# Spreading RMSNorm row factors over the partitions: products with diagonal matrices, or a transposition and a way through DRAM

### Which function is being tuned?

```python
def rmsnorm(x, g):
    return x * rsqrt(mean(x * x, axis=-1) + EPS) * g      # one factor per token (row)

u  = rmsnorm(x, g_pre) @ w_in         # x: 1024 tokens x 1024
kv = rmsnorm(mem, g_mem) @ w_mem_kv   # mem: 256 tokens x 1024
# u is split into the mLSTM part (q_m, k_m, v_m, gates i, f, o_m, z_m),
# the stick-breaking part (q_s, k_s, v_s, z_s) and the memory attention (q_c, z_c);
# kv is split into k_c, v_c
a_s = stick_breaking(q_s, k_s, v_s)          # 4 heads x 64, causal
a_c = softmax(q_c @ k_c.T / 8) @ v_c         # 4 heads x 64, 256 keys
a_m = mlstm_chunkwise(conv_silu(q_m), conv_silu(k_m), v_m, i, f)   # 4 heads x 128
out = x + rmsnorm(concat(gated a_m, a_s, a_c) @ w_out, g_post)
```

### What does the change do?

The diagonal matrices, the products with ones and the two copies out of PSUM go. TensorE transposes the factors (8 columns, later 2), ScalarE copies the turned rows to SBUF and stores them in a DRAM buffer (`rows`), and then reads them back from there with a DMA that gives the row to all 128 partitions. Both DMAs are started by ScalarE. The load of mem's rows waits for the first four squares and no longer for the products. Apart from that, one transposition of the stick-breaking part, `sb_turn(1, 1)`, goes ahead of eight products of `values(4)`, and on VectorE its copy `sb_turned(1, 1)` goes ahead of `sb_scan(2)`.

```diff
@@ SyncE
-            sp.wait_ge(bc_done, 1)
+            sp.wait_ge(sq_act, 4)
+            sp.wait_ge(sq_dve, 4)
             natural(4)
@@ TensorE
-            def spread_factors(tiles, b):
-                for first in range(tiles.start, tiles.stop, 4):
-                    some = slice(first, min(first + 4, tiles.stop))
-                    for part in range(2):
-                        last = pe.matmul(bank(b + (first - tiles.start) // 4, P * (some.stop - first)), ones_r[:, :],
-                                         diag[part][:, some, :], start=(part == 0), stop=(part == 1))
-                last.then_inc(bc_done, 1)
+            def turn_factors(first, n):
+                pe.transpose(bank(6, P, 0, n), rsx[:, first:first + n], ident[:, :]).then_inc(rows_turned, 1)
             for t in range(NT):
                 tokens(f"v_s{t}", "v_s", t)
-                if t == 5:
-                    pe.wait_ge(diag_ready, 2)
-                    spread_factors(slice(0, NT), 6)
+                if t == 4:
+                    pe.wait_ge(factors_ready, 1)
+                    turn_factors(0, NT)
...
             pe.wait_ge(lf_ready, 1)
-            pe.wait_ge(bc_ready, 1)
...
             tokens("mem_v1", "mem_v", 1)
+            pe.wait_ge(factors_ready, 2)
+            pe.wait_ge(rows_ready, 1)
+            turn_factors(NT, 2)
...
-            pe.wait_ge(diag_ready, 4)
-            pe.wait_ge(bank_free[4], 2)
-            spread_factors(slice(NT, NT + 2), 4)
...
             values(4, 0, KT)
             sb_turn(1, 0)
             sb_scores(2)
-            values(4, KT, LOW)
             sb_turn(1, 1)
-            values(4, LOW)
+            values(4, KT)
             sb_values(0)
@@ ScalarE
+            def rows_to_memory(tile, first, n):
+                done = 1 if first == 0 else 2
+                act.wait_ge(rows_turned, done)
+                func(tile[:, :], bank(6, P, 0, n), ACT.Copy).then_inc(rows_ready, 1)
+                act.wait_ge(rows_ready, done)
+                act.dma_start(rows[first:first + n, :], tile[:, :]).then_inc(s_rows, 16)
+            def from_memory(tile, first, n, landed, done):
+                act.wait_ge(s_rows, 16 * done)
+                act.dma_start(tile[:, :], bass.AP(rows.tensor, first, [[0, P], [1, n]])).then_inc(landed, 16)
             high("mem_k")
-            act.wait_ge(bc_done, 1)
-            func(rs_bc[:, :], ps[:, 6 * HALF:8 * HALF], ACT.Copy).then_inc(bc_ready, 1)
+            rows_to_memory(x_rows, 0, NT)
             act.wait_ge(s_mt, 16)
             for k in range(KT):
                 func(mt[:, 0, k, :], m_raw[:, k, :], ACT.Copy, ...).then_inc(hi_done, 1)
+            from_memory(rs_bc, 0, S, s_rs_bc, 1)
             high("mem_v")
...
                 copy_group(f"mem_v{n}", v_c[:, n, :], NM, kc_copied, n + 3)
+            rows_to_memory(mem_rows, NT, 2)
...
             for h in range(H - 1):
                 high_keys(h)
+            from_memory(rm_bc, S, NM, s_rm_bc, 2)
             high("v_m1")
-            act.wait_ge(bc_done, 2)
-            func(rm_bc[:, :], bank(4, NM), ACT.Copy).then_inc(bc_ready, 1)
@@ VectorE
-            dve.wait_ge(consts_ready, 1)
-            dve.tensor_copy(ones_r[:, :], ones[:, :])
-            def diagonals(tiles):
-                ...
             dve.wait_ge(factors_ready, 1)
-            diagonals(slice(0, NT))
             for t in range(4):
                 values_out(t)
...
             dve.wait_ge(ks_copied, 4)
-            dve.wait_ge(bc_ready, 1)
+            dve.wait_ge(s_rs_bc, 16)
             dve.tensor_tensor(k_s[:, :, :], k_s[:, :, :], rs_bc[:, :].unsqueeze(1).broadcast_to([P, 2, S]), ALU.mult
...
             low("q_c")
-            dve.wait_ge(factors_ready, 2)
-            diagonals(slice(NT, NT + 2))
...
             low("v_m1")
-            dve.wait_ge(bc_ready, 2)
+            dve.wait_ge(s_rm_bc, 16)
...
             conv_scale("q", 1)
+            sb_turned(1, 1)
             sb_scan(2)
-            sb_turned(1, 1)
             sb_share(2)
```

More of the change, by code:

```diff
@@ L112, in hybrid_block @@
 def hybrid_block(nc, x, x_t, gate_in, mem, mem_t, params, w_in, w_keys, w_gate, w_mem, w_out, g_head,
-                 g_post, out):
+                 g_post, out, rows):
     with ExitStack() as ctx:
@@ L181, in hybrid_block @@
         pc, pc_t = (place(q2, name, [P, S]) for name in ("pc", "pc_t"))
-        diag = [place(q3, f"diag_{part}", [P, NT + 2, P], F32R) for part in ("hi", "lo")]
-        ones_r = place(q3, "ones_r", [P, P], F32R)
+        q3 = again(r_b, 4 * S * 4)
         rm_bc = place(q3, "rm_bc", [P, NM])
+        x_rows, mem_rows = place(q3, "x_rows", [NT, P]), place(q3, "mem_rows", [2, P])
         bhi = place(again(r_b), "bhi", [P, KT, PW], F32R)
@@ L245, in hybrid_block @@
         mdiag = place(q, "mdiag", [H, H])
-        rs_hi, rs_lo = place(q, "rs_hi", [P, NT + 2], F32R), place(q, "rs_lo", [P, NT + 2])
         r_sq = dict(r_c, base=r_c["at"])
@@ L291, in hybrid_block @@
         ident_ready, consts_ready = sem("ident_ready"), sem("consts_ready")
-        sq_act, sq_dve, factors_ready, diag_ready, bc_done, bc_ready = (sem(n) for n in (
-            "sq_act", "sq_dve", "factors_ready", "diag_ready", "bc_done", "bc_ready"))
+        sq_act, sq_dve, factors_ready, rows_turned, rows_ready, s_rows, s_rs_bc, s_rm_bc = (sem(n) for n in (
+            "sq_act", "sq_dve", "factors_ready", "rows_turned", "rows_ready", "s_rows", "s_rs_bc", "s_rm_bc"))
         wk_hi, wk_lo, hi_done, lo_done = (sem(n) for n in ("wk_hi", "wk_lo", "hi_done", "lo_done"))
@@ L664, in _ @@
             tokens_pair("q_sc", "q_s", "q_c", OWN, LOW)
-            pe.wait_ge(diag_ready, 4)
-            pe.wait_ge(bank_free[4], 2)
-            spread_factors(slice(NT, NT + 2), 4)
             pe.wait_ge(mrow_ready, 1)
+            pe.wait_ge(rows_ready, 2)
             pe.matmul(bank(6, H), ones[0:H, :], mdiag[:, :], start=True, stop=True)
@@ L679, in _ @@
             pe.wait_ge(qt_ready, 1)
-            pe.wait_ge(bc_ready, 2)
+            pe.wait_ge(bank_free[4], 2)
             pe.wait_ge(bank_free[5], 2)
@@ L1680 @@
     args.append(nc.dram_tensor("out", (P, D), f32, kind="ExternalOutput").ap())
-    hybrid_block(nc, *args)
+    rows = nc.dram_tensor("rows", (NT + 2, P), f32).ap()
+    hybrid_block(nc, *args, rows)
     r = run_bass_kernel_spmd(nc, maps, core_ids=list(range(NCORES)))
```

### What does the profiler show before the change?

One profiled execution on the slowest core, in us unless ns is written; L12 is line 12 of the kernel. 1 busy time (PEld: TensorE's weight loads), 2 busy tenths in 40 slices (PEclk: granted clock), 3 DMA queues, 4 the chain that ended last, 5 costly groups with the idle time before them and its releaser, 6 DMA issues.

```text
span 244.4 us, 3568 instructions; the slowest of 8 cores (237.9 to 244.4 us)
## 1 busy us (share of the span) xinstructions
PE 230.4 (94%) x1445; PEld 203.6 (83%) x1445; DVE 170.7 (70%) x266; ACT 120.1 (49%) x167; POOL 2.9 (1%) x19
## 2 busy tenths in 40 slices
PE   7899999999899999999899998799999999999791
PEld 7678889999897998788688896689888889999681
DVE  0657552789896982568799800789998999789723
ACT  2657371486639719731732420645436555571322
POOL 4000000000000000000000000000000000000000
PEclk9999999998869999999999999999999999999997
DMA  5999849999504532003104119952236402924002
GB/s 118 322 328 324 272 146 241 324 318 339 205 13 172 206 86 46 0 0 113 62 0 131 44 21 324 223 206 78 94 121 225 172 0 20 381 118 174 0 0 86
DMA packets 12143, 36.99 MB, mean 151 GB/s; under 512 B 1248, under 2 KB 6368, under 8 KB 9824
## 3 DMA queue, kind: packets, MB, share of 16 engines
q1 hardware_dynamic: 11696, 36.48, 46.0%
q10 hardware_dynamic: 432, 0.29, 0.5%
HBM read 35.20 MB, written 0.52 MB: 146 GB/s over the span
## 4 chain that ended last, share of the span: by engine, by line
PE 59%; DVE 15%; DMA 12%; SPq 7%; ACT 4%; issue 2%; DVEq 0%; ACTq 0%
PE ps L532 42%; DMA nat<-in_x 8%; SPq L413 3%; DMA wraw<-in_w_in 3%; PE ps L896 3%; DVE wlo L1255 3%; PE ps L827 2%; SPq L394 2%; PE ps L766 2%; PE ps L770 1%; PE ps L741 1%; DVE mt L1302 1%; DVE v_s L1291 1%; PE ps L820 1%; ACT k_s L925 1%
## 5 line engine op out<-in xcount | busy, mean ns | idle before, releaser
L532 PE MATMUL ps<-whi,ht 128*128 128x256 f32 (+1 forms) x240 | 45.2, 339 | 0.0
L1255 DVE TENSOR_TENSOR wlo<-wraw,whi 128x2048 fp32r<-128x2048 f32 x15 | 34.3, 2285 | 13.1 <-ACT whi L925 12.7
L532 PEld LDWEIGHTS ps<-whi,ht 128*128 128x128 f32 x240 | 36.4, 190 | 5.2 <-issue 1.3
L925 ACT ACTIVATE whi<-wraw 128x2048 fp32r<-128x2048 f32 (+1 forms) x23 | 31.9, 1385 | 12.3 <-DMA wraw<-in_w_in 8.5
L532 PE MATMUL ps<-ht,whi 128*128 128x512 f32 x128 | 30.7, 392 | 2.5 <-ACT whi L925 2.5
L532 PEld LDWEIGHTS ps<-ht,whi 128*128 128x128 f32 x128 | 23.7, 188 | 7.6 <-issue 2.9
L532 PE MATMUL ps<-wlo,ht 128*128 128x256 f32 (+1 forms) x120 | 23.6, 339 | 0.0
L1412 DVE SCALAR_TENSOR_TENSOR k_m<-k_in,pt,k_m 128x512 f32<-128x512 f32 x24 | 18.0, 751 | 3.4 <-ACT k_m L925 2.8
L532 PEld LDWEIGHTS ps<-wlo,ht 128*128 128x128 f32 x120 | 18.4, 190 | 2.1 <-issue 0.2
L1234 DVE SCALAR_TENSOR_TENSOR ht<-x_raw,pt,ht 128x1024 fp32r<-128x1024 f32 (+1 forms) x10 | 10.7, 1070 | 12.2 <-ACT ht L925 12.0
L592 PE MATMUL ps<-ht,whi 128*128 128x512 f32 x64 | 16.9, 397 | 1.1 <-ACT whi L925 1.1
(11 more groups left out here) (261 smaller groups left out, 392.1 us busy)
## 6 DMA issues: line engine op xcount, KB each, us to landing
wraw<-in_w_in SPq DMA_DIRECT2D x12, 1024.0 KB, 6.4
nat<-in_x SPq DMA_DIRECT2D x4, 1024.0 KB, 9.9
x_raw<-in_x_t SPq DMA_DIRECT2D x6, 512.0 KB, 12.4
x_raw<-in_w_out SPq DMA_DIRECT2D x3, 1024.0 KB, 8.9
wraw<-in_w_mem_kv SPq DMA_DIRECT2D x2, 1024.0 KB, 14.4
braw<-in_w_in SPq DMA_DIRECT2D x2, 1024.0 KB, 6.9
x_raw<-in_x_t SPq DMA_DIRECT2D x4, 256.0 KB, 6.3
vraw<-in_w_in SPq DMA_DIRECT2D x1, 1024.0 KB, 18.1
```

The source lines that it names most:

```text
L532: last = pe.matmul(dst, stat(i, k), move(j, k), start=(n == 0), stop=(n == 3 * KT - 1))
L925: return act.activation(dst, src, f, **kwargs)
L1255: dve.tensor_tensor(lo, raw, hi.bitcast(F32), ALU.subtract).then_inc(w_lo, 1)
```

### How long did it take before?

| | before |
|---|---|
| measured, median of 3 | 244.12 us (243.91 to 245.96) |
| profiled execution | 246.47 us, span 244.4 us (core 0, the slowest; the others 237.9 to 241.4) |
| TensorE busy | 230.4 us (94%) |
| VectorE busy | 170.7 us (70%) |
| ScalarE busy | 120.1 us (49%) |
| chain that ended last | PE 59%, DVE 15%, DMA 12%, SP's queue 7%, ACT 4% |
| products with the diagonals (L632), in the chain | 2 of 256 columns: 0.23 us; 4 more of 512 columns stand ahead of `v_s6` |
| DMA engines' busy share, 48 to 54, 54 to 60, 60 to 66 us | 0.99, 0.94, 0.60 |
| DMA issue to landing, late in the kernel | `x_own` 512 KB 3.1 us, `gpost` (one row to 128 partitions, 512 KB) 4.5 us |
| VectorE's k_s scaling (start) to TensorE's L654 (start) | 58.42 to 66.47 us |
| transpositions of two 4-column tiles (L662, L663), in the chain | 0.11 us each |

### What happened to the run time?

The kernel now needs 5.1% more time.

The changed kernel took 256.88 us (median of 4 runs, 255.62 to 257.36) beside 244.01 us for the kernel before on the same chip. The ratio is 1.0507, with a 95% interval from 1.0467 to 1.0547: slower by 5.1%, 12.9 us between the medians.

The account below looks back on a forecast made before the run. TensorE, busy 94% of the span, was taken as the bound. Later gate sums +1.0 us, small products behind them -0.1, the wait at L748 -0.9: no change, 244.1 us, range 242.2 to 246.5 us.

Parts of the forecast that it names:

- the moved transposition: At L748, VectorE copies share_odd ahead of its scan, in a gap waiting for ScalarE; TensorE's 0.9 us wait goes.
- the length of the load: Load of x's factors (rs_bc), 512 KB from DRAM: 4 to 6 us, there at about 59.5 us, +1.0 us at L654.
- worst case: rs_bc lands at 62.5 us beside 1 MB loads; TensorE waits about 4 us at L654, lower clock: 247.5 us.
- The wait was put at the gate sums: At L654 VectorE decides: all from rs_bc down to there comes 1 us later, TensorE's 0.8 us gain becomes waiting.
- the high parts of `mt`: On ScalarE, eight high parts end about 54.4 us; only after them can it start the load of rs_bc.
- rm_bc has slack and costs nothing: The load of mem's factors (rm_bc) through DRAM has slack and adds nothing to the time.
- The work taken off TensorE: Six products of about 1.15 us go, two transpositions at 0.11 us come: 0.9 us less, 0.8 us ahead of L654.
- The 2.75 us of diagonals taken off VectorE: Ahead of L654, VectorE is relieved of 2.75 us of diagonals, yet then waits for rs_bc.

### Why was the prediction wrong?

**The main cause.** The kernel became 5.1% slower (256.88 against 244.01 us) because the 1024 factors of x reached SBUF at 66.0 us of the span, and VectorE waited 10.8 us for them ahead of unrelated work that TensorE needed; TensorE stood still for 9.2 us. With only these factors sent through DRAM the kernel took 254.48 us (1.0395). With VectorE's wait for them moved behind the gate chain, and the gates' exponential ahead of the squares of mem's rows on ScalarE, both ways through DRAM kept, it took 243.39 us (0.9949), though the load of the factors still took 9.0 to 12.0 us on the eight cores. With the order kept and the other large loads held back, so that the load took 3.8 to 5.6 us, it took 252.42 us (1.033). So the DMAs are slow, and what turns that into lost time is the position of two waits in the order of two engines. The 0.9949 is no gain of the way through DRAM: the moved transposition alone gives 0.9939.

**The step that failed: the length of the load.** The prediction saw this path, the late load of x's factors holding up VectorE, and put 4 to 6 us on the load and +1.0 us on the kernel. The 4 to 6 us came from a load of the same form late in the kernel that took 4.5 us with quieter engines. The load took 11.5 us, from 54.53 to 66.01, and VectorE began to scale the keys 7.7 us later than before instead of 1 us. In this stretch the DMA engines moved 295 GB/s x 11.48 us = 3.4 MB, of which the load's 0.5 MB is 15%. With the large loads of the other queue held back it took 3.8 to 5.6 us. The size was read off quiet engines and applied to full ones. The Trainium skill, in DMA: Bandwidth & Descriptors, "Issuing engines are not separate DMA queues", says that transfers started by ScalarE and SyncE end up on the same 16 DMA engines and interleave. By that rule ScalarE's load had no lane of its own, and these runs agree: on core 0, 11.5 us beside the large loads, 5.6 us with them held back.

**A nearer row stood in the same list.** In the kernel before, two loads give one row to all 128 partitions, 512 KB in all (size, then us from issue to landing):

```profile
g_row<-in_g_head SPq DMA_DIRECT2D x1, 512.0 KB, 12.0
...
gpost<-in_g_post SPq DMA_DIRECT2D x1, 512.0 KB, 4.5
```

The prediction took the second. The first was started at 146.1 us, where the DMA engines were 0.94 to 0.96 busy, as they were at 54 us. It stood behind a 1 MB load in its own queue, so the row doesn't say what part of the 12.0 us is the transfer; as a bound for a load among full engines it was close to the 11.5 us measured.

**Its worst case was too mild for the same reason.** It named a landing at 62.5 us and a kernel of 247.5 us; the landing was 66.0 us. The range, up to 246.5 us, left 2.4 us above the forecast.

**What else hung on the wait.** The wait was put at the gate sums, but TensorE met it one step earlier, at the low part of the `mem_v` weights, also behind the scaling of `k_s` on VectorE. The idle stretch was followed by work at a granted clock of 0.50, which added about 1.2 us to the delay on core 0.

**The store was left out of the sum.** Four kilobytes took 5.8 us from issue to landing. ScalarE had finished the high parts of `mt` at 52.6 us and waited until 54.5 us for the store before it could start the load. The prediction had 54.4 us as well, but as the end of the high parts of `mt`, which it read off the kernel before: the right number by luck.

**"rm_bc has slack and costs nothing" was wrong.** A store of 1 KB and a load of 128 KB took 4.9 and 6.8 us on the slowest core, and VectorE waited 2.2 us for the load. With mem's factors alone through DRAM, and the moved transposition, the ratio was 1.005; the transposition alone had 0.9939. The quotient is 1.011, about 2.7 us (1.5 to 3.9 us by the two intervals), if the transposition is worth the same in both. It is no fixed price, since with the two waits moved both ways together cost next to nothing.

**The moved transposition was right.** It was said to take away a wait of 0.9 us, with VectorE's copy in a gap where it waited for ScalarE. Alone it took the kernel from 244.82 to 243.68 us; the interval of the ratio, 0.991 to 0.9968, has the 0.9 us in it, and the wait was gone.

**The work taken off TensorE** was put at 0.9 us. In the changed kernel it was swallowed by the wait. No run isolates it. The 2.75 us of diagonals taken off VectorE entered no term; the two products that make them take 2.4 us, and with the conversions ahead of them 2.8 us.

The parts multiply to the whole: 1.0395 / 0.9939 = 1.046 for the way of x's factors, 1.011 for that of mem, and 0.994 for the transposition give 1.051, against 1.0507 measured. Each part carries an uncertainty of some 0.5%, so the agreement is closer than it had to be.

### What carries over to other kernels?

Before a small result goes through DRAM, price both legs with rows taken while the DMA engines are as full as they will be there: here the load that takes 4 to 6 us with the large loads held back took 11 us beside them, and the stores of 1 and 4 KB took 3.7 to 6.6 us. Then look at what stands behind the wait on the engine that needs the result, and behind every load that shares the engines with it. Moving two waits behind unrelated work, with every DMA kept, turned a loss of 5.1% into a gain of 0.5%, which is what another part of the change gives by itself: the way through DRAM was made harmless, not profitable.

### What was not expected of the hardware?

- A load of 512 KB, started by ScalarE in a stretch in which SyncE's loads kept the engines 0.99 to 1.00 busy, got 15% of the bytes on core 0 and needed 10.6 to 11.5 us on all eight cores.
- The stores to DRAM were slow though they were tiny. That of 4 KB took 5.3 to 6.6 us over all runs and cores; on core 0 of the changed kernel the engines were 0.96 busy meanwhile. That of 1 KB took 3.7 to 5.2 us where ScalarE waited for it, and 4.9 us on core 0 of the changed kernel, where the engines' busy share was 0.63. The runs don't separate the write itself from what it met.
- After 9 us without work TensorE ran from 72 to 78 us at a granted clock of 0.50, on all eight cores. The kernel before also had a low clock near this place, 0.63 from 66 to 72 us on core 0 with a wait of only 1.0 us, so of the lower clock only the part beyond that belongs to the change.
